# HGRN pair levels without a diagonal level, a norm folded into an attention scale, and buffers laid out anew

**Profile.** One profiled execution on the slowest core, in us unless ns is written; L12 is line 12 of the kernel. 1 busy time (PEld: TensorE's weight loads), 2 busy tenths in 40 slices (PEclk: granted clock), 3 DMA queues, 4 the chain that ended last, 5 costly groups with the idle time before them and its releaser, 6 DMA issues.

```text
span 2742.0 us, 39492 instructions
## 1 busy us (share of the span) xinstructions
PE 2732.5 (100%) x14396; PEld 2339.9 (85%) x14396; DVE 1976.7 (72%) x2588; ACT 1452.4 (53%) x2050; POOL 159.8 (6%) x97
## 2 busy tenths in 40 slices
PE   9999999999999999999999999999999999999999
PEld 8888888888888888888888888888888888888888
DVE  6776857777776766777776779567777767976676
ACT  5456655445446555545445657554454475665543
POOL 0000000000000000000000221000000012210000
PEclk9999999999999999999999999999999999999999
DMA  7555445655565445555565444446555654454564
GB/s 234 195 185 178 136 156 174 198 194 184 197 204 171 137 154 178 182 184 186 194 195 210 154 138 154 153 155 199 197 180 189 210 184 139 139 169 139 175 194 137
DMA packets 315281, 481.92 MB, mean 176 GB/s; under 512 B 15392, under 2 KB 196128, under 8 KB 314912
## 3 DMA queue, kind: packets, MB, share of 16 engines
q1 hardware_dynamic: 314880, 480.30, 53.1%
q10 hardware_dynamic: 288, 0.07, 0.0%
HBM read 479.26 MB, written 1.05 MB: 175 GB/s over the span
## 4 chain that ended last, share of the span: by engine, by line
PE 92%; DVE 5%; ACT 2%; POOL 1%; issue 0%; DMA 0%; SPq 0%; DVEq 0%; ACTq 0%; POOLq 0%
PE bank L359 46%; PE bank L552 21%; PE bank L550 11%; PE bank L464 4%; PE bank L1594 2%; PE bank L906 2%; DVE w_low L331 1%; PE bank L926 1%; PE bank L378 1%; PE bank L1661 0%; POOL w_low L347 0%; POOL w_low L350 0%; DVE x_res L835 0%; PE bank L1627 0%; ACT w_high L326 0%
## 5 line engine op out<-in xcount | busy, mean ns | idle before, releaser
L331 DVE TENSOR_TENSOR w_low<-raw,w_high 128x2048 fp32r<-128x2048 f32 x435 | 1011.9, 2327 | 412.6 <-ACT w_high L326 411.9
L326 ACT ACTIVATE w_high<-raw 128x2048 fp32r<-128x2048 f32 x435 | 830.9, 1911 | 523.0 <-PE bank L359 260.7
L359 PE MATMUL bank<-w_high,xT_parts 128*128 128x512 f32 x2304 | 745.5, 396 | 1.5 <-DVE w_low L331 1.5
L552 PE MATMUL bank<-xT_parts,w_high 128*128 128x512 f32 x2560 | 619.4, 391 | 0.0
L552 PEld LDWEIGHTS bank<-xT_parts,w_high 128*128 128x128 f32 x2560 | 472.8, 188 | 92.6
L359 PEld LDWEIGHTS bank<-w_high,xT_parts 128*128 128x128 f32 x2304 | 432.8, 188 | 90.6 <-issue 2.6
L359 PE MATMUL bank<-w_low,xT_parts 128*128 128x512 f32 x1152 | 448.7, 389 | 0.0
L550 PEld LDWEIGHTS bank<-xT_parts,w_low 128*128 128x128 f32 x2560 | 334.5, 191 | 16.7
L550 PE MATMUL bank<-xT_parts,w_low 128*128 128x256 f32 x2560 | 339.5, 282 | 0.0
L648 ACT ACTIVATE siluT<-gateT 128x256 f32<-128x256 f32 x160 | 66.8, 418 | 408.1 <-DVE gateT L707 407.7
L359 PEld LDWEIGHTS bank<-w_low,xT_parts 128*128 128x128 f32 x1152 | 216.7, 188 | 42.0
(11 more groups left out here) (296 smaller groups left out, 2918.9 us busy)
## 6 DMA issues: line engine op xcount, KB each, us to landing
raw<-in_w_in SPq DMA_DIRECT2D x288, 512.0 KB, 4.6
raw<-in_ffn_w_in SPq DMA_DIRECT2D x176, 512.0 KB, 4.6
raw<-in_ffn_wd SPq DMA_DIRECT2D x88, 512.0 KB, 4.2
raw<-in_ffn_w_out SPq DMA_DIRECT2D x88, 512.0 KB, 4.1
raw<-in_ffn_wg SPq DMA_DIRECT2D x86, 512.0 KB, 4.0
raw<-in_ffn_wu SPq DMA_DIRECT2D x86, 512.0 KB, 4.9
raw<-in_w_out SPq DMA_DIRECT2D x32, 512.0 KB, 4.5
raw<-in_w_branch_a SPq DMA_DIRECT2D x16, 512.0 KB, 4.4
```

Source lines behind the costliest of these rows:

```text
L326: nc.scalar.activation(wh[slot][:], raw[slot][:], ACT.Copy).then_inc(high_done[slot], 1)
L331: nc.vector.tensor_tensor(wl[slot][:], raw[slot][:], wh[slot][:].bitcast(F32), ALU.subtract).then_inc(low_done[slot], 1)
L359: mm = pe.matmul(o[:, 0:n], x[:, rows], w[slot][:, col + j * n:col + (j + 1) * n], start=start and first, stop=stop and last)
L552: mm = pe.matmul(bank[:], wh[s][:, w], xhl[:, kt, :, :], start=kt == 0, stop=False, skip_group_check=True)
```

**Starting point.**

| what | value |
|---|---|
| time, median of 3 | 2743.74 us (2743.28 to 2743.88) |
| profiled execution, its own time | 2743.83 us |
| span of its profile | 2742.0 us |
| PE busy | 2732.5 us (100%) |
| PEld busy | 2339.9 us (85%) |
| DVE busy | 1976.7 us (72%) |
| ACT busy | 1452.4 us (53%) |
| POOL busy | 159.8 us (6%) |
| 512-column products in the costliest groups of the page | 8320 |
| chain that ended last | PE 92%, DVE 5%, ACT 2%, POOL 1% |

**Computes.**

```python
f = lb + (1.0 - lb) * jax.nn.sigmoid(hf)
q_a, k_a, v_a, log_f = jax.nn.silu(hq), 1.0 - f, hi, jnp.log(f)      # per head, 128 wide
# HGRN, written as pairs of tokens s <= t (the reference goes by chunks of 64 with a carried state):
#   gcum = cumsum(log_f); attn[t, s] = sum_k q[t,k] * k[s,k] * exp(gcum[t,k] - gcum[s,k]); o = attn @ v
o_a = rms(o_a) * hgrn_out_norm * silu(hg)
y_a = o_a @ w_branch_a
q_b = apply_rope(rms(heads(aq)) * qn, cos, sin)
k_b = apply_rope(rms(heads(ak)) * kn, cos, sin)
# s = q_b @ k_b.T * dh ** -0.5, windowed and dilated mask, softmax over the three groups together, @ v_b
merged = sigmoid(ga) * y_a + sigmoid(gb) * y_b
x = x + merged @ w_out
```

**Change tried.** The diagonal level goes. Block L of the remaining levels now takes the decays relative to token L of the block in place of token L-1, and its keys reach one token further (L+1 of them), so that the pair of token L with itself comes out of the same product; the masks are widened by that token. Queries of a level go to a buffer of their own. The pair of a tile's first token with itself is made by a small product of VectorE (`own`) and one small matmul against a column of ones. The mask is applied with two predicated copies of the late columns instead of four of all columns; `att` is cleared by a memset for each half. The second half's decays are made at units 11 to 13 in place of 9. The query norm is no longer multiplied into the queries: it becomes the scalar of the operation that adds the attention mask, and key norm and gain are one operation per head. Sine and cosine products take both tiles in one operation. The arena of shared buffers comes first, at a multiple of 1024 bytes, and `sums` moves ahead of `konst`.

```diff
-LEVELS = 9
+LEVELS = 8
...
-LINKS = {1: 44, 2: 32}
+LINKS = {1: 44, 2: 28}
...
+        def aligned(size):
+            gap = -(-(-nc.sbuf_base // 32) * 32) % size
+            if gap:
+                sb("gap", [P, gap // 4])
+
+        ARENA = 94 * 1024
+        aligned(1024)
+        arena = sb("arena", [P, ARENA // 4])
+        base = nc.sbuf_base - ARENA
         raw = [sb(f"raw{s}", [P, UNIT]) for s in range(SLOTS)]
         wh = [sb(f"w_high{s}", [P, UNIT], F32R) for s in range(SLOTS)]
         wl = [sb(f"w_low{s}", [P, UNIT], F32R) for s in range(SLOTS)]
         X = sb("x_res", [P, TT, D])
         xhl = sb("xT_parts", [P, KT, 2, SEQ], F32R)
         xh, xl = xhl[:, :, 0, :], xhl[:, :, 1, :]
+        sums = sb("sums", [P, 2 * P], F32R)
         konst = sb("konst", [P, P])
         kblk = sb("kblk", [P, NKB])
         cols = sb("cols", [P, NCOL])
         gain0 = sb("gain0", [P, KT])
         grow = kblk[:, NK1:NK1 + D]
         neghalf = sb("neghalf", [P, 16])
-        sums = sb("sums", [P, 2 * P], F32R)
...
-        att = over("hg_att", [P, 4, 3, P], 32)
+        att = over("hg_att", [P, 4, TT, P], 32)
+        attx = over("hg_att_cross", [P, 4, P], 36)
+        qlt = over("q_late", [P, 4, P], 70)
+        own = over("first_pairs", [P, 4, TT], 72)
...
-                        pe.matmul(o[:, P:SEQ], att[:, h, 2, :], v[:, 0, :], start=True, stop=False)
+                        pe.matmul(o[:, P:SEQ], attx[:, h, :], v[:, 0, :], start=True, stop=False)
...
+                pe.wait_ge(A_done, at2(lay, NHG, n + 1))
                 if lev == 0:
-                    pe.wait_ge(k_done, at2(lay, 2, hf + 1))
-                else:
-                    pe.wait_ge(A_done, at2(lay, 2 * (LEVELS - 1), (LEVELS - 1) * hf + lev))
+                    pe.wait_ge(own_done, at2(lay, 2, hf + 1))
+                    pe.wait_ge(sums_set, 1)
+                    pe.matmul(wk[0][0:1, 0:16].rearrange("p (n s) -> p n s", s=2)[:, :, 0], ones[:, 0:1], own[:].rearrange("p h t -> p (h t)"),
+                              start=True, stop=True)
                 for h in range(4):
-                    hd = 4 * hf + h
                     if lev == LEVELS - 1:
                         mm = pe.matmul(wk[0][:, h * P:(h + 1) * P], Av[:, h, 0:P], Av[:, h, P:SEQ], start=True, stop=True)
                         continue
                     for tl in range(TT):
                         cs = slice(tl * P, (tl + 1) * P)
                         out = wk[h // 2][:, (h % 2) * SEQ + tl * P:(h % 2) * SEQ + (tl + 1) * P]
-                        if lev == 0:
-                            mm = pe.matmul(out, kT[:, hd, cs], qT[:, hd, cs], start=True, stop=True)
-                            continue
-
-                        L = 1 << (lev - 1)
-                        late = [x.rearrange("p (b l) -> p b l", l=2 * L)[:, :, L:2 * L] for x in (out, Av[:, h, cs])]
-                        mm = pe.matmul(late[0], Av[:, h, cs], late[1], start=True, stop=True)
+                        L = 1 << lev
+                        late = qlt[:, h, tl * HD:(tl + 1) * HD].rearrange("p (b l) -> p b l", l=L)
+                        mm = pe.matmul(out.rearrange("p (b l) -> p b l", l=2 * L)[:, :, L:2 * L], Av[:, h, cs], late, start=True, stop=True)
...
-                    i = (LEVELS - 1) * hf + lev
                     if lev < LEVELS - 1:
-                        L = 1 << (lev - 1)
+                        L = 1 << lev
                         d = dl[:].rearrange("p h (b l) -> p (h b) l", l=2 * L)
-                        act.wait_ge(diff_ready, at2(lay, 2 * (LEVELS - 2), (LEVELS - 2) * hf + lev))
+                        act.wait_ge(diff_ready, at2(lay, 2 * (LEVELS - 1), (LEVELS - 1) * hf + lev + 1))
                         nc.scalar.activation(d[:, :, L:2 * L], d[:, :, L:2 * L], ACT.Exp)
                         nc.scalar.activation(d[:, :, 0:L], d[:, :, 0:L], ACT.Exp, scale=-1.0).then_inc(dec_done, 1)
                     else:
-                        act.wait_ge(A_done, at2(lay, 2 * (LEVELS - 1), i - 1))
+                        act.wait_ge(A_done, at2(lay, NHG, n))
...
-                for hf, step in ((0, 6), (1, 9)):
+                for hf, step in ((0, 6), (1, 12)):
...
-                if 0 <= n < NHG and n % LEVELS:
+                if 0 <= n < NHG:
                     hf, lev = divmod(n, LEVELS)
-                    L = 1 << (lev - 1)
-                    dve.wait_ge(dec_done, at2(lay, 2 * (LEVELS - 1), (LEVELS - 1) * hf + lev))
-                    if lev == 1:
+                    L = 1 << lev
+                    hs = slice(4 * hf, 4 * hf + 4)
+                    if lev == 0:
                         dve.wait_ge(hq_out, at2(lay, 2, hf + 1))
+                        if hf == 1:
+                            dve.wait_ge(lev_done, at2(lay, NHG, 1))
+                        first = [x.rearrange("p h (t s) -> p h t s", t=TT)[:, :, :, 0] for x in (qT[:, hs, :], kT[:, hs, :])]
+                        nc.vector.tensor_tensor(own[:], first[0], first[1], ALU.mult).then_inc(own_done, 1)
+                        if hf == 0:
+                            link(dve, nc.vector.memset(att[:], 0.0))
+                    dve.wait_ge(dec_done, at2(lay, NHG, n + 1))
                     dve.wait_ge(lev_done, at2(lay, NHG, n))
-                    view = [x.rearrange("p h (b l) -> p (h b) l", l=2 * L)
-                            for x in (Av[:], dl[:], qT[:, 4 * hf:4 * hf + 4, :], kT[:, 4 * hf:4 * hf + 4, :])]
-                    nc.vector.tensor_tensor(view[0][:, :, L:2 * L], view[1][:, :, L:2 * L], view[2][:, :, L:2 * L], ALU.mult)
-                    nc.vector.tensor_tensor(view[0][:, :, 0:L], view[1][:, :, 0:L], view[3][:, :, 0:L], ALU.mult).then_inc(A_done, 1)
+                    view = [x.rearrange("p h (b l) -> p (h b) l", l=2 * L) for x in (Av[:], dl[:], qT[:, hs, :], kT[:, hs, :])]
+                    if lev == LEVELS - 1:
+                        late, keys = view[0][:, :, L:2 * L], L
+                    else:
+                        late, keys = qlt[:].rearrange("p h (b l) -> p (h b) l", l=L), L + 1
+                    nc.vector.tensor_tensor(late, view[1][:, :, L:2 * L], view[2][:, :, L:2 * L], ALU.mult)
+                    nc.vector.tensor_tensor(view[0][:, :, 0:keys], view[1][:, :, 0:keys], view[3][:, :, 0:keys], ALU.mult).then_inc(A_done, 1)
 
                 n = u - HG0 - 1
                 if 0 <= n < NHG:
@@ -1822,17 +1834,21 @@
                     if lev == LEVELS - 1:
                         dve.wait_ge(lev_done, at2(lay, NHG, n + 1))
                     if lev == LEVELS - 1:
-                        a = nc.vector.tensor_copy(att[:, :, 2, :], wk[0][:].rearrange("p (h s) -> p h s", h=4))
+                        a = nc.vector.tensor_copy(attx[:], wk[0][:].rearrange("p (h s) -> p h s", h=4))
                     else:
-                        mask = kblk[:, K2_LEV + lev * P:K2_LEV + (lev + 1) * P].unsqueeze(1).broadcast_to((P, 2, P))
+                        L = 1 << lev
+                        mask = kblk[:, K2_LEV + lev * P:K2_LEV + (lev + 1) * P].rearrange("p (b l) -> p b l", l=2 * L)[:, :, L:2 * L]
                         if n == LEVELS:
                             dve.wait_ge(pvh_done, at2(lay, 2, 1))
-                        for h in range(4):
-                            src = wk[h // 2][:, (h % 2) * SEQ:(h % 2 + 1) * SEQ].rearrange("p (t s) -> p t s", t=TT)
-                            if lev == 0:
-                                a = nc.vector.tensor_tensor(att[:, h, 0:2, :], src, mask, ALU.mult)
-                            else:
-                                a = nc.vector.copy_predicated(att[:, h, 0:2, :], mask.bitcast(U32), src)
+                        if lev == 0:
+                            if hf == 1:
+                                link(dve, nc.vector.memset(att[:], 0.0))
+                            nc.vector.tensor_copy(att[0:1, :, :, 0].rearrange("p h t -> p (h t)"),
+                                                  wk[0][0:1, 0:16].rearrange("p (n s) -> p n s", s=2)[:, :, 0])
+                        for i in range(2):
+                            src, dst = [x.rearrange("p x (b l) -> p x b l", l=2 * L)[:, :, :, L:2 * L]
+                                        for x in (wk[i][:].rearrange("p (x s) -> p x s", x=4), att[:, 2 * i:2 * i + 2].rearrange("p h t s -> p (h t) s"))]
+                            a = nc.vector.copy_predicated(dst, mask.unsqueeze(1).broadcast_to((P, 4, P // (2 * L), L)).bitcast(U32), src)
                     a.then_inc(lev_out, 1)
...
-                    for tt in range(TT):
-                        sin = kblk[:, K2_SIN + tt * DH:K2_SIN + (tt + 1) * DH].unsqueeze(1).broadcast_to((P, ATT_HEADS, DH))
-                        nc.vector.tensor_tensor(r8[:, tt, :, 0:H], x[:, tt, :, H:DH], sin[:, :, 0:H], ALU.mult)
-                        nc.vector.tensor_tensor(r8[:, tt, :, H:DH], x[:, tt, :, 0:H], sin[:, :, H:DH], ALU.mult)
-                    for tt in range(TT):
```

(99 more changed lines are left out.)

**Forecast.** TensorE was taken to bound the kernel: 7.2 us saved on four diagonal bursts less 0.8 us for the small products, net 6.4 us from 2743.74, forecast 2737.3 us, range 2732.5 to 2741.0.

**Outcome.** Change in run time: -0.27%.

The changed kernel takes 2735.95 us (median of 10 runs, 2735.63 to 2736.31) against 2743.53 us before (2743.14 to 2743.89): 7.6 us less, ratio 0.9973 with a 95% interval of 0.9964 to 0.9981. The profiled execution took 2735.64 us against 2743.83 us.

The account below looks back on a forecast made before the run.

Parts of the forecast that it names:

- That only TensorE's own instructions move the end: TensorE bounds the kernel; removing the diagonal level's four bursts, two per layer, saves 1.80 us each, 7.2 us.
- That the small product costs 0.2 us each: One added small matmul per half, two records at 0.11 us each: some 0.2 us, 0.8 us over four.
- That VectorE's savings count for nothing: VectorE loses mask products and half the predicated copies' elements, gains a memset per half; its work stays hidden.
- That new places of the buffers might cost or give some nanoseconds on each product: TensorE's reads collide more with other engines': 1 ns per 512-column product costs 8.3 us, giving 2745.6 us; or the reverse.
- That the new order makes no new wait, or at most a few tenths of a microsecond: HGRN level chain shifts earlier, second half's decays two units later but ahead of use: at most a few tenths on TensorE.

**Why the prediction was right, and where it was not.**

**That only TensorE's own instructions move the end: right in the main, and this is the main cause.** With the diagonal products put back alone, their results unused, the kernel took 2742.75 us against 2735.95 us: 6.80 of the 7.6 us of gain are TensorE's time for the 32 diagonal matmuls. A burst of eight matmuls of 128 columns stands between two products for 1.93 us where 0.227 us is the plain distance, 1.70 us net, and the next start is 0.09 us late too; where the burst was put back the distance grew by 1.79 us. The prediction had put 1.80 us on each burst, 7.2 us in the sum, and this held: 7.15 us by the distances at the four places, 6.8 us by the medians.

**That the small product costs 0.2 us each: mis-sized.** The place with the small product is 0.32 us longer, 1.3 us in four places where 0.8 had been put. The pace of two records was not what to go by. Issued four times in each place in place of once, it added 0.15 us there, 0.05 us a product, and 0.3 us to the time (2736.27 us). Nearly all of its 0.32 us is paid once in each place.

**That VectorE's savings count for nothing: this step failed.** It was drawn from a list of waits in which TensorE's waits for the low parts of the weights stood with 1.5 us in two pieces, and nothing was put in the sum for them. They were one wait in each layer of the second block, behind the transposes of an attention chunk after unit 33, where VectorE ended a rope chunk late and made the next unit's low part until 1704.57 us. (A unit is 128 x 2048 weight values; VectorE makes its low part, the remainder of the rounding, before TensorE can go on.) On the distance of the products each was worth 0.97 or 0.98 us, more than the 0.73 us that the trace sets beside it, and in the changed kernel both are gone: 1.95 us. Before, VectorE worked without a gap from 1682.95 us to the end of that low part, and the gate products of the HGRN output stood in between. After, they came two units earlier, and VectorE stood idle for 1.53 us ahead of the same chunk:

```profile
1693.70 2.35 DVE L1938 TENSOR_TENSOR hg_gate<-hg_gate,hg_v 128x1024 f32<-128x1024 f32 x2
```

```profile
1691.15 2.19 DVE L1968 SCALAR_TENSOR_TENSOR stage<-stage,rstd_a,cols 128x128 f32<-128x128 f32 x8 [1.53 <-POOL rstd_a L2017]
```

That VectorE's shorter queue took the waits away is read from these traces; no one part of it alone brought them back: with the gate products alone put back two units later the kernel took 2735.90 us, and with the attention's VectorE work (norms, gains, rope, mask) alone as before 2736.43 us, where 0.47 us of wait came at unit 31 of each layer and none at unit 33. Which sum of parts the wait needs, the two together or with the later end of the HGRN chain, was not isolated.

The Trainium skill's page "Perfetto Trace Analysis" says, in its section "Optimization Strategy", to look for the gaps between slices on the engine that one optimizes and then for the instruction that ends them. The trace agrees: the profiles before and after both have TensorE at 100% of the span, and the gap behind the transposes, 0.73 us as listed and 0.97 us in the distance of starts, stood in the trace of before.

**That new places of the buffers might cost or give some nanoseconds on each product: the right danger, and wrongly left out of the middle.** In the changed kernel the 512-column groups run as before, so nothing of the gain or loss is theirs. But with the buffers put in the order and at the 128-byte boundary of before, and all else changed, the kernel took 2748.91 us, 13.0 us more. The products whose stationary operand lies in the arena (the 94 KiB in which most buffers share space) then went at up to 0.233 in place of 0.227 us; the 1920 of them with the feed-forward net's hT account for 8.6 us, and 2.2 us lay on products with neither operand in the arena. The same order with the arena 384 bytes higher, so that its address leaves the same remainder by 1024 as the weight buffers, took 2735.89 us. So the part of the change that looks like tidying is what keeps it a gain: its smaller masks and larger norm buffer shift what lies behind them, and with the old order and the 128-byte boundary the change was a loss of 5.4 us. The kernel before had escaped this, as its arena happened to lie at the weight buffers' remainder. The prediction's reason, collisions of TensorE's reads with those of other engines, was not tested; the runs show only that the address matters.

The Trainium skill's page "TensorE: Matmul & The Clock Gate", section "Step-by-step: what each phase is for", says that TensorE has two read ports for its two operands, so that loading the next weights does not take bandwidth from the running product. No run here shows the ports, nor which of them was slowed: at one offset of the two buffers there is no loss, at another 3 to 6 ns a product. The Trainium skill's page "SBUF — State Buffer", section "Operand start alignment", lets a float32 operand start at any multiple of 4 bytes, and calls that a matter of legality and not of speed. The trace agrees: the start at 131840 is an allowed one and was slower.

**That the new order makes no new wait, or at most a few tenths of a microsecond: right.** In the changed trace the distance over every level that stands alone is 1.93 us, the first at unit 9 included once the small product is taken off; the second half's decays, two units later, hold up nothing. One small wait is new: over the transposes of unit 31 the distance is 1.11 us in place of 1.02, 0.18 us in the two layers, and it is gone (1.03 us) with the gate products two units later.

**The total.** Predicted 2737.3 us, measured 2735.95. By the distances in the two traces, the levels gone give 7.3 us where 7.2 had been put, the small products cost 1.3 in place of 0.8, the waits at unit 33 give 1.95 in place of 0 and the new wait costs 0.2: 7.8 us in place of the predicted 6.4. The errors partly offset one another: 1.95 us left at nothing on the one side, 0.5 us too little for the small products, the new wait and the steps named below on the other. That the total came within 1.4 us is in part luck. The two profiled executions differ by 8.2 us, the medians by 7.6. The rest is small and partly open: the changed trace is 1.13 us ahead at its first paired product, in the lead-in where a part of the first weights landed sooner, and 0.77 us behind in tiny steps elsewhere. In the traces of the other kernels with the change that first product starts between 33.7 and 33.9 us, also with the weight buffers at their old places, against 33.5 and, before, 34.6; with a single trace of before, how much of it is chance is not settled.

**What to carry to other kernels.**

Where one engine is at 100%, price a removed burst by the distances of the plain instructions from the one before it to the second one behind it, less their ordinary distances; here that gave 1.79 us a burst, 7.15 us for four, and the run with the bursts put back was 6.80 us slower by the medians and 7.1 us in its profile. Put every entry of that engine's list of waits into the sum or say why it stays: 1.5 us in the list were 1.95 us of time. When a change makes any buffer smaller or larger, look at where the buffers of TensorE's two operands start, and set a boundary that fixes it: 384 bytes were worth 13.0 us here.

**What the runs showed of the hardware that was not expected.**

- A 512-column product with its stationary operand in a buffer 640 bytes off (by the remainder of 1024) from the moving operand's started every 0.233 us over 18 of them, against 0.227 us at offset 0 (two placements of offset 0, remainders 0 and 128, gave 2735.95 and 2735.89 us).
- The bursts of the HGRN levels, with both operands in the moved buffer, felt it less: their distance was 1.94 in place of 1.93 us.
- A float32 matmul of 8 columns against one column of weights cost 0.05 us when it followed another of its kind, and 0.32 us as the one between a large product and a burst.
- With VectorE only 72% busy over the span, one late low part of weights behind short transposes cost TensorE 0.97 us.
